# Projection matmuls in the up stage, a later table load and a summed square, earlier splits: one change to a decoder step on eight cores

## The chip, the cores and the metric

One Trainium2 chip, eight cores (two dies of four). Every core runs the same program on its own tokens. The metric is the device time of one execution in microseconds, that of the slowest core. A core has TensorE (PE; its weight loads are listed as PEld), VectorE (DVE), ScalarE (ACT), GpSimd (POOL), SyncE (SP, which here only issues loads), and 16 DMA engines. Cores 0 and 1, 2 and 3, 4 and 5, 6 and 7 are called neighbours here.

## The reference, cut to what matters

One layer of a hybrid decoder. After the mixer groups and the output projection comes the part that the change touches:

```python
def layer_out(h, o_sb, o_cm, p, ...):
    ...
    h = h + o @ w_out
    f = rmsnorm(h, g_ffn)
    h = h + (jax.nn.silu(f @ w_gate) * (f @ w_up)) @ w_down
    h = h + jax.nn.sigmoid(rmsnorm(h, g_ple) @ w_ple_gate) * (p @ w_ple_proj)
    return h
```

`D_MODEL` is 2048, `D_FF` 5632, p has 256 features. There are 512 prompt tokens and 8 sample tokens, so each core has 64 + 1 = 65 tokens (`MINE`) and needs all weights. Everything is float32. `p @ w_ple_proj` depends on inputs alone and on nothing that the layer computes.

## The kernel before

**Weights** come in units of 128 x 2048 float32 (1.049 MB), 206 of them, in the order of the list `UNITS` (lines 66 to 78): the mixer's units, eight units `os` of the output projection, then eleven chunks of four `gate` and four `up` units, 44 `down` units with the two projection units `p` ahead of the last four, and 16 units `ple` (the gate of the input embedding). SyncE issues one load after another (line 471). A load goes into a ring of buffers; `plan_ring` hands buffers out in the order in which they become free, and `release` says when: a split unit once VectorE has split it, a `p` unit once TensorE has done both its groups (`proj_ready`). The wait stands in SyncE's queue ahead of the issue, so what is behind it waits too. The ring has three early buffers, seven late ones and a middle one (slot 10), which is given up from the unit `MIDDLE_UNTIL` on (line 121), since its memory is also that of `proj`.

**Splits.** For precise products a weight is split into a high and a low part. A job is half a unit: ScalarE copies the high part (`split_high`, line 614), VectorE subtracts it (`split_low`, line 861), and TensorE does three products per block (`three`, line 1196). Six jobs have places for their parts, so splits run at most six jobs ahead of TensorE. The 32 jobs of the mixer are counted first, then the feed-forward's from 0: chunk n has jobs 16n to 16n + 15, the first eight for gate, the rest for up.

**Output projection.** TensorE makes 16 tiles of h in four banks; VectorE adds each to h (line 1115), ScalarE squares it (line 776), and after every four tiles both make the parts `f_hi` (line 782) and `f_lo` (line 1122). At the tiles named in `EARLY_FFN` (line 89) both also split one of the first gate jobs, ahead of those parts.

**Feed-forward.** In chunk n TensorE does gate and up, ScalarE the silu at job 12, VectorE the product; TensorE turns the product of the chunk before behind job 7 (line 1478). Then the down stage: 88 jobs into four banks.

**The tail.** ScalarE and VectorE copy the four banks out, TensorE turns them in four groups (line 1526), and then multiplies the two `p` units in four groups of eight matmuls (line 1533), which ScalarE takes into `proj` (line 827). Meanwhile VectorE adds h, multiplies by the gain (line 1162), ScalarE makes `g_hi` (line 822), VectorE `g_lo` (line 1155). ScalarE loads the table for Ln and Exp (line 811) ahead of the g parts, and squares h between two takes of the projection (line 833). VectorE waits for all four takes (line 1167) ahead of its next split. In the last stage, 32 jobs of gate products, TensorE sums the squares with 16 matmuls behind job 2 (line 1563), ScalarE takes the root behind its split of job 8, and each finished group goes through sigmoid, a transposition (line 1541), a product and a sum into y.

Of the kernel before, what the change touches and what calls it, by code (L numbers as in the profile page):

```python
# [62 lines left out]
OC_AFTER = {4: (0,), 5: (2,), 6: (4,), 7: (6,)}  # L63
OC_LAST = 7
SPLIT = [("k", i) for i in range(HEADS)] + [("v", i) for i in range(V_UNITS)]
UNITS = [SPLIT[0], ("q", 0), ("u", 0), SPLIT[1]]
# [7 lines left out]
UNITS += [("os", i) for i in range(KT // 2)]  # L74
for n in range(FFN_CHUNKS):
    UNITS += [("gate", 4 * n + i) for i in range(4)] + [("up", 4 * n + i) for i in range(4)]
UNITS += [("down", i) for i in range(FT - 4)] + [("p", i) for i in range(2)] + [("down", i) for i in range(FT - 4, FT)]
UNITS += [("ple", i) for i in range(KT)]
# [9 lines left out]
JOB_SLOTS = 3  # L88
EARLY_FFN = {9: 0, 10: 1, 13: 2, 14: 3}
FFN_BEFORE = 5  # L90
# [3 lines left out]
GATE_JOBS = CHUNK_JOBS // 2  # L94
UP_JOBS = CHUNK_JOBS * FFN_CHUNKS


# [22 lines left out]
MIDDLE_SLOT = EARLY_SLOTS + LATE_SLOTS  # L120
MIDDLE_FROM, MIDDLE_UNTIL = ("v", 6), ("down", FT - 4)
LATE_JOBS = JOB_SLOTS - 1
# [52 lines left out]
def build(nc, w_units, x_t, x_own, p_t, cache_k, cache_v, page_table, g_mix, g_out, g_ffn, g_ple, g_q, g_k, ln_g,  # L175
          ln_b, w_s_t, b_s, sb_bias, w_s00, b_s0, key_mask, mix_mask, y_t, k_t, v_rows, v_s_t, chunk_v_t):
    with ExitStack() as ctx:
# [3 lines left out]
        def sem(name):  # L181
            return ctx.enter_context(nc.semaphore(name))
# [144 lines left out]
        def block_of(i, b):  # L327
            return unit_slot(i)[:, b * P:(b + 1) * P]
# [62 lines left out]
        def proj_ps(a):  # L391
            return banks[:, a, 0:4 * WIDE].rearrange("p (k n) -> p k n", n=WIDE)

# [6 lines left out]
        def page_slot(n):  # L400
# [42 lines left out]
            "f_hi_done", "f_lo_done", "hidden_hi_done", "hidden_lo_done", "down_done", "down_last"))  # L443
        sig_done, y_done = sem("sig_done"), sem("y_done")

# [147 lines left out]
        def _(act):  # L593
# [178 lines left out]
            for m in range(KT):  # L772
                act.wait_ge(h_done, m + 1)
                if m >= 4:
                    act.wait_ge(h_sq_used, m - 3)
                act.activation(h_sq[:, m % 4, 0:MINE], h[:, m, :], ACT.Square).then_inc(h_sq_done, 1)
                if m in EARLY_FFN:
                    split_high(JOBS + EARLY_FFN[m])
                if m % 4 == 3:
                    part = slice(m - 3, m + 1)  # L780
                    act.wait_ge(hg_done, m + 1)
                    act.activation(f_hi[:, part, :], hg[:, part, :], ACT.Copy).then_inc(f_hi_done, 1)
            split_high(JOBS + FFN_BEFORE - 1)
            act.wait_ge(h_sum_ready, 1)
# [13 lines left out]


            for job in range(FFN_BEFORE, FFN_JOBS + PLE_AHEAD):  # L800
                split_high(JOBS + job)
                n, at = divmod(job, CHUNK_JOBS)
                if at == GATE_JOBS + 4:
                    if n < FFN_CHUNKS:
                        gate(n)
                    if 1 <= n <= FFN_CHUNKS:
                        high_hidden(n - 1)
            for a in range(3):
                act.wait_ge(job_used, JOBS + FFN_JOBS - 1 + a // 2)
                act.activation(down[0:MINE, a * 512:(a + 1) * 512], banks[0:MINE, a, :], ACT.Copy).then_inc(down_done, 1)  # L810
            act.preload_act_table_set("natural_log_exp_and_others")

# [6 lines left out]
            for a in range(GROUPS):  # L819
# [3 lines left out]
                if a < GROUPS - 1:  # L823
                    split_high(PLE_FIRST + PLE_AHEAD + a)
            def take_proj(a):
                act.wait_ge(proj_ready, a + 1)
                act.activation(proj[:, 4 * a:4 * a + 4, :], proj_ps(a)[:, :, 0:MINE], ACT.Copy).then_inc(proj_done, 1)

            take_proj(0)
            take_proj(1)  # L830
            for a in range(GROUPS):
                part = slice(4 * a, 4 * a + 4)
                act.activation(f[:, part, :], h[:, part, :], ACT.Square).then_inc(last_sq_done, 1)
            take_proj(2)
            take_proj(3)
            for job in range(PLE_AHEAD + GROUPS - 1, PLE_JOBS):
# [11 lines left out]
        def _(dve):  # L848
# [263 lines left out]
            for m in range(KT):  # L1112
                dve.wait_ge(os_ready, m + 1)
                dve.wait_ge(oc_taken, KT // 2)
                chained(dve.tensor_tensor(h[:, m, :], h[:, m, :], tile_ps(m), ALU.add), h_done)
                dve.tensor_scalar(hg[:, m, :], h[:, m, :], gain_ffn[:, m:m + 1], None, ALU.mult).then_inc(hg_done, 1)
                if m in EARLY_FFN:
                    split_low(JOBS + EARLY_FFN[m])
                if m % 4 == 3:
                    part = slice(m - 3, m + 1)  # L1120
                    dve.wait_ge(f_hi_done, m // 4 + 1)
                    dve.tensor_tensor(f_lo[:, part, :], hg[:, part, :], f_hi[:, part, :], ALU.subtract).then_inc(f_lo_done, 1)

            def multiply(n):
# [41 lines left out]
            low_g(GROUPS - 1)  # L1166
            dve.wait_ge(proj_done, GROUPS)

            def finish(n):
                dve.wait_ge(sig_turned, n + 1)  # L1170
                tiles = slice(4 * n, 4 * n + 4)
                chained(dve.tensor_tensor(y[:, tiles, :], down_turned_ps(n), proj[:, tiles, :], ALU.mult))
                dve.tensor_tensor(y[:, tiles, :], y[:, tiles, :], h[:, tiles, :], ALU.add).then_inc(y_done, 1)

            for job in range(PLE_AHEAD, PLE_JOBS):
                split_low(PLE_FIRST + job)
                if job >= 14 and job % 8 == 6:
                    finish(job // 8 - 1)
# [4 lines left out]
        def _(pe):  # L1183
# [297 lines left out]


            for job in range(UP_JOBS):
                pe.wait_ge(w_lo_done, JOBS + job + 1)
# [16 lines left out]
                if at == GATE_JOBS - 1 and n:  # L1501
                    turn_hidden(n - 1)


# [16 lines left out]
            for a in range(GROUPS):  # L1521
# [5 lines left out]
                mm.then_inc(down_turned, 1)  # L1527
            for a in range(GROUPS):
                if a % 2 == 0:
                    n = after_load("p", a // 2)  # L1530
                for t in range(4 * a, 4 * a + 4):
                    for k in range(2):
                        mm = pe.matmul(proj_ps(a)[:, t % 4, :], block_of(n, t % 8 * 2 + k), wide(p_wide, k),  # L1533
                                       start=k == 0, stop=k == 1)
                mm.then_inc(proj_ready, 1)

# [7 lines left out]
            for job in range(0, PLE_JOBS, 2):  # L1544
                pe.wait_ge(w_lo_done, PLE_FIRST + job + 2)
                n, at = divmod(job, 8)
                if at == 0:
                    pe.wait_ge(proj_done, n + 1)
                acc = gate_ps(n)[:, at // 4 * 256:(at // 4 + 1) * 256]
# [8 lines left out]
                mm.then_inc(job_used, 2)  # L1558
                if job == 2:
                    pe.wait_ge(last_sq_done, GROUPS)  # L1560
                    pe.wait_ge(final_done, GROUPS)
                    for k in range(KT):
                        mm = pe.matmul(r_own_ps, f[:, k, :], ones[:, 0:1], start=k == 0, stop=k == KT - 1)
                    mm.then_inc(last_sum_ready, 1)
                if n and at == 2:
# [100 lines left out]
```

## Time and profile before

| | us |
|---|---|
| median of 3 runs (888.66 to 946.08) | 889.13 |
| the profiled execution | 889.29 |
| its span, slowest core (1) | 887.6 |
| spans of the eight cores | 877.3 to 887.6 |
| spans of cores 2, 4, 7 | 885.9, 886.9, 886.5 |
| busy on core 1: TensorE, VectorE, ScalarE | 838.3, 519.9, 427.2 |
| HBM read | 229.97 MB |

The span runs from the first to the last instruction of a core. Busy time of TensorE contains overlaps, as its matmuls are pipelined and their ends are modelled. The granted clock is given in parts of full speed: 1.00 is 2.4 GHz, 0.50 is 1.2 GHz. The DMA share is the mean busy share of the core's 16 DMA engines. In the chain of waits, each piece is released by the one before it.

### The profile page before, as it was taken

What the parts mean: (1) busy time and instruction counts of PE and PEld (TensorE: products, weight loads), DVE (VectorE), ACT (ScalarE), POOL (GpSimd) and SP (SyncE); (2) the same over time, 40 slices, a digit from 0 to 9 for tenths busy, and PEclk for the clock granted to TensorE, in tenths of its full rate; (3) what the DMA queues carried; (4) which work ended last, traced back from release to release, by engine and by line L of the source; (5) the groups of instructions that cost most, each with busy time, mean ns of one, the idle gap of its engine ahead of it and who ended that gap; (6) DMA issues with size and microseconds to landing.
All of it is one profiled execution on the core that took longest, in us unless ns stands there. A gap on an engine that the chain in (4) does not pass through costs nothing.

```text
span 887.6 us, 12021 instructions; the slowest of 8 cores (877.3 to 887.6 us)
## 1 busy us (share of the span) xinstructions
PE 838.3 (94%) x5016; PEld 651.7 (73%) x5016; DVE 519.9 (59%) x595; ACT 427.2 (48%) x496; POOL 43.9 (5%) x64
## 2 busy tenths in 40 slices
PE   3979999999999899999999999999997999996998
PEld 3979999999778788899755555555543555543898
DVE  4722222112366423413799899887878787775775
ACT  4621111112432310102787777776666776664674
POOL 4220000000011201000000000000000000000000
PEclk9999999999999999989999999999999999998999
DMA  8683445555233534799899999999999999999791
GB/s 258 218 275 139 152 167 191 191 192 192 97 118 119 196 122 162 255 326 327 284 342 342 346 328 344 340 345 331 344 342 343 335 338 340 346 331 347 267 350 66
DMA packets 36790, 231.82 MB, mean 261 GB/s; under 512 B 5824, under 2 KB 6592, under 8 KB 10496
## 3 DMA queue, kind: packets, MB, share of 16 engines
q1 hardware_dynamic: 33264, 220.00, 72.4%
q0 software_dynamic: 2752, 8.93, 3.0%
q10 hardware_dynamic: 720, 2.12, 0.8%
q8 instruction: 39, 0.64, 0.3%
q14 instruction: 15, 0.12, 0.1%
HBM read 229.97 MB, written 1.07 MB: 260 GB/s over the span
## 4 chain that ended last, share of the span: by engine, by line
PE 69%; DMA 24%; DVE 4%; ACT 2%; issue 1%; SPq 0%; ACTq 0%
PE banks L1196 34%; DMA late_ring<-w_units 13%; PE banks L1224 10%; PE banks L1232 10%; PE banks L1347 6%; DMA ring<-w_units 4%; DMA middle_ring<-w_units 3%; PE banks L1190 2%; DVE splits L861 2%; DMA x_raw<-x_t 2%; PE banks L1387 2%; ACT splits L614 1%; PE banks L1282 1%; PE banks L1533 1%; PE banks L1429 1%
## 5 line engine op out<-in xcount | busy, mean ns | idle before, releaser
L861 DVE TENSOR_TENSOR splits<-late_ring,splits 128x1024 fp32r<-128x1024 f32 x127 | 151.9, 1222 | 31.7 <-ACT splits L614 30.2
L614 ACT ACTIVATE splits<-late_ring 128x1024 fp32r<-128x1024 f32 x127 | 130.5, 1056 | 50.3 <-DMA late_ring<-w_units 27.1
L1196 PE MATMUL banks<-splits,f_hi 128*65 128x512 f32 x472 | 147.9, 394 | 2.4 <-DVE splits L861 2.3
L614 ACT ACTIVATE splits<-ring 128x1024 fp32r<-128x1024 f32 x87 | 90.6, 1054 | 102.6 <-PE banks L1387 72.1
L861 DVE TENSOR_TENSOR splits<-ring,splits 128x1024 fp32r<-128x1024 f32 x87 | 104.9, 1221 | 50.6 <-ACT splits L614 47.4
L1224 PE MATMUL banks<-x_hi,splits 128*128 128x258 f32 x512 | 88.1, 290 | 14.6 <-DVE splits L861 13.9
L1196 PEld LDWEIGHTS banks<-splits,f_hi 128*65 128x65 f32 x472 | 62.7, 136 | 47.7 <-DVE splits L861 6.2
L1232 PE MATMUL banks<-x_mine,ring 128*128 128x112 f32 (+1 forms) x768 | 91.4, 280 | 6.4 <-DMA ring<-w_units 5.8
L1232 PEld LDWEIGHTS banks<-x_mine,ring 128*128 128x128 f32 x768 | 90.0, 197 | 6.7 <-DMA ring<-w_units 6.0
L1196 PE MATMUL banks<-splits,f_lo 128*65 128x512 f32 x236 | 92.8, 393 | 0.0
L861 DVE TENSOR_TENSOR w_lo_late<-late_ring,w_hi_late 128x1024 fp32r<-128x1024 f32 x61 | 73.3, 1222 | 20.8 <-ACT w_hi_late L614 19.5
L1224 PEld LDWEIGHTS banks<-x_hi,splits 128*128 128x128 f32 x512 | 73.3, 193 | 14.8 <-issue 14.8
L1196 PE MATMUL banks<-splits,x_hi 128*128 128x512 f32 x256 | 83.1, 406 | 0.0
L1196 PE MATMUL banks<-splits,hidden_hi 128*65 128x512 f32 x232 | 74.5, 403 | 8.0 <-DVE hidden L1131 6.5
L614 ACT ACTIVATE w_hi_late<-late_ring 128x1024 fp32r<-128x1024 f32 x61 | 63.1, 1056 | 28.9 <-DMA late_ring<-w_units 19.6
L1196 PEld LDWEIGHTS banks<-splits,x_hi 128*128 128x128 f32 x256 | 48.0, 192 | 10.6 <-issue 0.5
L1196 PEld LDWEIGHTS banks<-splits,hidden_hi 128*65 128x65 f32 x232 | 31.2, 138 | 33.5 <-DVE splits L861 12.8
L1224 PE MATMUL banks<-x_lo,splits 128*128 128x258 f32 x256 | 52.3, 286 | 0.0
L1196 PE MATMUL banks<-splits,x_lo 128*128 128x512 f32 x128 | 50.9, 398 | 0.0
L921 DVE SCALAR_TENSOR_TENSOR z<-banks,bias,m_key 128x256 f32<-128x256 f32 x8 | 3.9, 483 | 77.2 <-PE banks L1263 77.2
L1196 PEld LDWEIGHTS banks<-splits,f_lo 128*65 128x65 f32 x236 | 31.9, 135 | 22.4
L1196 PE MATMUL banks<-splits,hidden_lo 128*65 128x512 f32 x116 | 46.3, 399 | 0.0
(230 smaller groups left out, 1204.3 us busy)
## 6 DMA issues: line engine op xcount, KB each, us to landing
late_ring<-w_units SPq DMA_DIRECT2D x102, 1024.0 KB, 26.2
ring<-w_units SPq DMA_DIRECT2D x89, 1024.0 KB, 10.7
middle_ring<-w_units SPq DMA_DIRECT2D x14, 1024.0 KB
x_raw<-x_t SPq DMA_DIRECT2D x4, 516.0 KB, 15.0
x_raw<-x_t ACTq DMA_DIRECT2D x3, 516.0 KB, 13.2
ring<-w_units SPq DMA_DIRECT2D x2, 512.0 KB, 10.2
h<-x_own SPq DMA_DIRECT2D x1, 520.0 KB, 8.7
y_t<-y SPq DMA_DIRECT2D x4, 130.0 KB, 3.0
```

The source lines that it names most:

```text
L614: act.activation(w_high(job), src, ACT.Copy).then_inc(w_hi_done, 1)
L861: dve.tensor_tensor(w_low(job), src, w_high(job), ALU.subtract)\
L921: dve.scalar_tensor_tensor(out=z[:, :, hd, :], in0=z_ps.rearrange("p (c n) -> p c n", n=OWN), scalar=bias[:, hd:hd + 1], in1=m_key[:, :, : ...
L1190: return pe.matmul(dst, ones[:, :], src, start=first, stop=last)
L1196: mm = pe.matmul(acc, s, m, start=first and n == 0, stop=last and n == 2, **kw)
L1224: mm = pe.matmul(k_ps(hd)[:, a, :], w, x[:, k, a * HALF:(a + 1) * HALF], start=k == 0 and n == 0, stop=k == KT - 1 and n == 2)
L1232: mm = pe.matmul(acc, block_of(n, k), moving(k), start=k == 0, stop=k == KT - 1)
L1282: mm = pe.matmul(cum, tri[:, :] if later == c else ones[:, :], soft[:, later, :, :].rearrange("p h n -> p (h n)"), start=later == c, stop= ...
L1347: mm = pe.matmul(acc, block_of(n, t % 2 * HEADS + hd), wide(moving, hd), start=hd == 0, stop=hd == HEADS - 1)
L1387: mm = pe.matmul(vs_ps, xs_pair[:, 2 * k:2 * k + P], w, start=k == 0 and w is w_h, stop=k == KT - 1 and w is w_l)
L1429: mm = pe.matmul(av_ps[:, hd * OWN:(hd + 1) * OWN], v_tok[:, c, hd * P:(hd + 1) * P], z[:, c, hd, :], start=c == 0, stop=c == SLOT_CHUNKS - 1)
L1533: mm = pe.matmul(proj_ps(a)[:, t % 4, :], block_of(n, t % 8 * 2 + k), wide(p_wide, k), start=k == 0, stop=k == 1)
```

## The change

1. `UNITS`: the two `p` units stand ahead of the gate units of chunks 7 and 9, and no longer in the down stage.
2. `project(a)`: TensorE does the projection's four groups behind jobs 3 and 11 of chunks 7 and 9, in banks 5 and 7; ScalarE takes each six jobs later. VectorE waits for a group of it only ahead of the product into y; TensorE waits for it no longer in the last stage.
3. The middle buffer is given up from `("gate", 24)` on, as `proj` is now written in the up stage.
4. The table load stands behind the four squares.
5. The squares are summed over the 16 tiles by one VectorE reduction behind its split of job 4 of the last stage, and TensorE does one matmul on the sum, behind jobs 4 and 5.
6. `EARLY_FFN` names tiles 7, 8, 10 and 12, and the splits stand behind the f parts of the same tile.

```diff
+P_CHUNKS = (7, 9)
 for n in range(FFN_CHUNKS):
+    if n in P_CHUNKS:
+        UNITS.append(("p", P_CHUNKS.index(n)))
     UNITS += [("gate", 4 * n + i) for i in range(4)] + [("up", 4 * n + i) for i in range(4)]
-UNITS += [("down", i) for i in range(FT - 4)] + [("p", i) for i in range(2)] + [("down", i) for i in range(FT - 4, FT)]
+UNITS += [("down", i) for i in range(FT)]
...
-EARLY_FFN = {9: 0, 10: 1, 13: 2, 14: 3}
+EARLY_FFN = {7: 0, 8: 1, 10: 2, 12: 3}
...
+P_AT = {CHUNK_JOBS * n + GATE_JOBS * half + 3: 2 * i + half for i, n in enumerate(P_CHUNKS) for half in range(2)}
+TAKE_P = {job + 6: a for job, a in P_AT.items()}
...
-MIDDLE_FROM, MIDDLE_UNTIL = ("v", 6), ("down", FT - 4)
+MIDDLE_FROM, MIDDLE_UNTIL = ("v", 6), ("gate", 24)
...
         def proj_ps(a):
-            return banks[:, a, 0:4 * WIDE].rearrange("p (k n) -> p k n", n=WIDE)
+            return banks[:, 5 + 2 * (a % 2), 0:4 * WIDE].rearrange("p (k n) -> p k n", n=WIDE)
...
                 act.activation(h_sq[:, m % 4, 0:MINE], h[:, m, :], ACT.Square).then_inc(h_sq_done, 1)
-                if m in EARLY_FFN:
-                    split_high(JOBS + EARLY_FFN[m])
                 if m % 4 == 3:
                     part = slice(m - 3, m + 1)
                     act.wait_ge(hg_done, m + 1)
                     act.activation(f_hi[:, part, :], hg[:, part, :], ACT.Copy).then_inc(f_hi_done, 1)
+                if m in EARLY_FFN:
+                    split_high(JOBS + EARLY_FFN[m])
...
             for job in range(FFN_BEFORE, FFN_JOBS + PLE_AHEAD):
                 split_high(JOBS + job)
+                if job in TAKE_P:
+                    take_proj(TAKE_P[job])
...
-            act.preload_act_table_set("natural_log_exp_and_others")
...
-            take_proj(0)
-            take_proj(1)
             for a in range(GROUPS):
                 part = slice(4 * a, 4 * a + 4)
                 act.activation(f[:, part, :], h[:, part, :], ACT.Square).then_inc(last_sq_done, 1)
-            take_proj(2)
-            take_proj(3)
+            act.preload_act_table_set("natural_log_exp_and_others")
...
             low_g(GROUPS - 1)
-            dve.wait_ge(proj_done, GROUPS)
...
             for job in range(PLE_AHEAD, PLE_JOBS):
                 split_low(PLE_FIRST + job)
+                if job == 4:
+                    dve.wait_ge(last_sq_done, GROUPS)
+                    dve.tensor_reduce(cm_tmp_wide[:, 0:MINE], f[:, :, :].rearrange("p k n -> p n k"), AXIS.X, ALU.add)\
+                        .then_inc(last_added, 1)
...
+            def project(a):
+
+                n = after_load("p", a // 2)
+                if a >= 2:
+                    pe.wait_ge(proj_done, a - 1)
+                for t in range(4 * a, 4 * a + 4):
+                    for k in range(2):
+                        mm = pe.matmul(proj_ps(a)[:, t % 4, :], block_of(n, t % 8 * 2 + k), wide(p_wide, k),
+                                       start=k == 0, stop=k == 1)
+                mm.then_inc(proj_ready, 1)
...
                 if at == GATE_JOBS - 1 and n:
                     turn_hidden(n - 1)
+                if job in P_AT:
+                    project(P_AT[job])
...
-                if job == 2:
-                    pe.wait_ge(last_sq_done, GROUPS)
-                    pe.wait_ge(final_done, GROUPS)
-                    for k in range(KT):
-                        mm = pe.matmul(r_own_ps, f[:, k, :], ones[:, 0:1], start=k == 0, stop=k == KT - 1)
-                    mm.then_inc(last_sum_ready, 1)
+                if job == 4:
+                    pe.wait_ge(last_added, 1)
+                    pe.matmul(r_own_ps, cm_tmp_wide[:, 0:MINE], ones[:, 0:1], start=True, stop=True)\
+                        .then_inc(last_sum_ready, 1)
```

## Rows read from the trace of the kernel before

**Rows 1.** Busy us by stretch, core 1: length, engines with (instructions), clock, DMA share, GB/s.

```profile
432.00:575.00 143.00, 143.00 (x639) 84.67 (x638) 129.87 (x116) 115.63 (x118) 0.00 (x0) 1.00 1.00 338
575.00:803.00 228.00, 216.76 (x927) 122.74 (x926) 180.01 (x159) 153.19 (x157) 0.00 (x0) 0.99 1.00 339
823.00:834.00 11.00, 9.07 (x85) 8.67 (x84) 7.05 (x15) 10.23 (x20) 0.00 (x0) 1.00 0.56 202
```

**Rows 2.** Chain of waits of core 1, 815 to 850 us: start, duration, what.

```profile
814.81 8.59 PE banks L1196 x37
...
824.77 7.20 PE banks L1533 x64
...
832.41 1.24 DVE splits L861
...
833.70 7.37 PE banks L1196 x48
841.07 1.84 PE banks L1563 x32
```

**Rows 3.** Timeline of VectorE, core 1, g parts: start, duration, instruction, idle before.

```profile
824.47 0.43 DVE L1162 TENSOR_TENSOR y<-h,gain_ple 128x260 f32<-128x260 f32 x1
...
829.55 0.43 DVE L1155 TENSOR_TENSOR g_lo<-y,g_hi 128x260 fp32r<-128x260 f32 x1 [0.83 <-ACT g_hi L822]
```

**Rows 4.** Timeline of ScalarE and TensorE, core 1, in and behind the down stage.

```profile
798.52 2.01 ACT L614 ACTIVATE splits<-late_ring 128x1024 fp32r<-128x1024 f32 x2 [1.05 <-DMA late_ring<-w_units]
...
803.49 0.40 PE L1196 MATMUL banks<-splits,hidden_lo 128*65 128x512 f32 x1
...
816.89 2.01 ACT L614 ACTIVATE w_hi_late<-ring 128x1024 fp32r<-128x1024 f32 x2 [0.66 <-DMA ring<-w_units]
...
824.03 1.28 ACT L811 ACT_TABLE_LOAD   x1
```

**Rows 5.** Groups by form, VectorE: the only kind of reduction in the kernel.

```profile
L965 DVE TENSOR_REDUCE z_s<-pages 128x8 f32<-128x1024 f32 x8 | 9.8, 1220 | 0.3
```

**Rows 6.** Waits of SyncE, 790 to 888 us: total us, times, longest.

```profile
SPq L471 <- PE banks L1533: 29.3, 2, 26.1
```

**Rows 7.** Timeline of TensorE and ScalarE, core 1, chunks 7 to 10.

```profile
596.71 0.65 PE L1196 MATMUL banks<-splits,f_hi 128*65 128x512 f32 x2
...
606.00 2.01 ACT L614 ACTIVATE w_hi_late<-late_ring 128x1024 fp32r<-128x1024 f32 x2 [1.59 <-DMA late_ring<-w_units]
608.84 2.01 ACT L614 ACTIVATE splits<-late_ring 128x1024 fp32r<-128x1024 f32 x2 [0.83 <-DMA late_ring<-w_units]
...
649.69 2.01 ACT L614 ACTIVATE splits<-middle_ring 128x1024 fp32r<-128x1024 f32 x2 [0.35 <-DMA middle_ring<-w_units]
...
662.64 2.01 ACT L614 ACTIVATE w_hi_late<-late_ring 128x1024 fp32r<-128x1024 f32 x2 [1.52 <-DMA late_ring<-w_units]
```

**Rows 8.** Loads issued at 420.5 and 828.4 us: time from issue to landing.

```profile
DMA to landing us min/median/max: 5.6/5.6/5.6
...
DMA to landing us min/median/max: 6.3/6.3/6.3
```

**Rows 9.** Core 4: its span, timeline in chunk 7, chain of waits in the tail.

```profile
core 4 of [0, 1, 2, 3, 4, 5, 6, 7], span 886.9 us
...
598.71 0.65 PE L1196 MATMUL banks<-splits,f_hi 128*65 128x512 f32 x2
...
610.04 2.01 ACT L614 ACTIVATE splits<-late_ring 128x1024 fp32r<-128x1024 f32 x2 [0.41 <-DMA late_ring<-w_units]
...
834.62 5.86 PE banks L1196 x48
```

**Rows 10.** Busy us by stretch as in rows 1: core 1 twice, core 0 once.

```profile
819.00:825.00 6.00, 5.81 (x39) 3.89 (x38) 4.12 (x7) 3.70 (x5) 0.00 (x0) 1.00 0.99 410
834.00:837.00 3.00, 3.00 (x17) 3.00 (x16) 3.00 (x4) 0.28 (x1) 0.00 (x0) 0.51 0.99 303
...
818.00:824.00 6.00, 6.00 (x58) 6.00 (x56) 4.40 (x11) 5.99 (x12) 0.00 (x0) 1.00 0.35 112
```

More of the change, by code:

```diff
@@ L443, in build @@
             "f_hi_done", "f_lo_done", "hidden_hi_done", "hidden_lo_done", "down_done", "down_last"))
-        sig_done, y_done = sem("sig_done"), sem("y_done")
+        sig_done, y_done, last_added = sem("sig_done"), sem("y_done"), sem("last_added")
         job_used = sem("job_used")
@@ L797, in high_hidden, with take_proj @@
                                ACT.Copy).then_inc(hidden_hi_done, 1)
+            def take_proj(a):
+                act.wait_ge(proj_ready, a + 1)
+                act.activation(proj[:, 4 * a:4 * a + 4, :], proj_ps(a)[:, :, 0:MINE], ACT.Copy).then_inc(proj_done, 1)
             for job in range(FFN_BEFORE, FFN_JOBS + PLE_AHEAD):
                 split_high(JOBS + job)
+                if job in TAKE_P:
+                    take_proj(TAKE_P[job])
                 n, at = divmod(job, CHUNK_JOBS)
@@ L824, in _ @@
                     split_high(PLE_FIRST + PLE_AHEAD + a)
-            def take_proj(a):
-                act.wait_ge(proj_ready, a + 1)
-                act.activation(proj[:, 4 * a:4 * a + 4, :], proj_ps(a)[:, :, 0:MINE], ACT.Copy).then_inc(proj_done, 1)
-            take_proj(0)
-            take_proj(1)
             for a in range(GROUPS):
@@ L1116, in _ @@
                 dve.tensor_scalar(hg[:, m, :], h[:, m, :], gain_ffn[:, m:m + 1], None, ALU.mult).then_inc(hg_done, 1)
-                if m in EARLY_FFN:
-                    split_low(JOBS + EARLY_FFN[m])
                 if m % 4 == 3:
@@ L1122, in _ @@
                     dve.tensor_tensor(f_lo[:, part, :], hg[:, part, :], f_hi[:, part, :], ALU.subtract).then_inc(f_lo_done, 1)
+                if m in EARLY_FFN:
+                    split_low(JOBS + EARLY_FFN[m])
             def multiply(n):
@@ L1166, in _ @@
             low_g(GROUPS - 1)
-            dve.wait_ge(proj_done, GROUPS)
             def finish(n):
                 dve.wait_ge(sig_turned, n + 1)
+                dve.wait_ge(proj_done, n + 1)
                 tiles = slice(4 * n, 4 * n + 4)
@@ L1527, in _ @@
                 mm.then_inc(down_turned, 1)
[L1528 to L1535, printed above, removed]
             def turn_sig(n):
@@ L1546, in _ @@
                 n, at = divmod(job, 8)
-                if at == 0:
-                    pe.wait_ge(proj_done, n + 1)
                 acc = gate_ps(n)[:, at // 4 * 256:(at // 4 + 1) * 256]
```

## Prediction, made before the changed kernel was run

> **What bounds the kernel now.** I read the busy time by stage first. From 432 to 575 us TensorE is busy all the time, and the loads are too: the core's 16 DMA engines have a busy share of 1.00 at 338 GB/s. From 575 to 803 us the DMA share is still 1.00 at 339 GB/s, while TensorE has 11 us without work. So from about 575 us to the end of the down stage the weight loads set the pace. One unit is 1.049 MB, 3.1 us at that rate. Only from 823 to 834 us does the DMA share fall, to 0.56 [rows 1]. This gives the two rules for what follows: work taken off an engine before 575 us, or between 575 us and the last down unit, is worth nothing so long as the loads do not pause, and each microsecond of pause in the loads is lost. After the last down unit the chain of waits counts.
>
> That chain is short [rows 2]. The down stage ends at 823.4, the four groups of the projection take 7.20 us of TensorE, ScalarE takes the last of them out at 832.0, VectorE then splits (1.24 us, at 832.41) and TensorE's gate products for the input embedding start at 833.70. Two 24-matmul jobs later the 16 matmuls that sum the squares take 1.84 us. From there to the end TensorE works without a gap.
>
> **The tail, part by part.** (a) *The projection leaves the tail.* VectorE today has its last `g_lo` ready at 829.98 (829.55 + 0.43) [rows 3], but waits for `proj_done`, so its split of the second job starts at 832.41. Without that wait it starts where the `g_lo` ends: 2.4 us off the path, not 7.2, since the g parts run beside the projection.
> (b) *The table load.* Today it runs from 824.03 to 825.31 ahead of the first `g_hi` [rows 4], whose input is ready at 824.90 (824.47 + 0.43) [rows 3]. Moved away it gives 0.4 us. In its new place, after the squares, it stands beside TensorE's first four gate jobs, which take at least 5.86 us [rows 2, 9]. A second automatic load for the squares would cost 1.28 us in the same cover, so I count nothing; if that cover were gone, it would be 1.3 us.
> (c) *The sum of squares.* 32 matmul pieces (16 matmuls in two passes) of 1.84 us become one matmul, 2 pieces: 1.7 us off the path. VectorE gets a reduction over 1040 elements. The nearest row is a reduction of 1024 elements, 1.22 us [rows 5], but that one reads neighbours and this one reads with a step of 65 elements. So 1.2 to 2.4 us; I take 1.2 by that row. VectorE's splits of the fifth and sixth jobs (1.2 us each) follow the splits of the first four, so the sixth is ready some 8 us after `g_lo`, and TensorE wants it after 1.3 + 5.9 to 7.4 us: at 1.2 us this is level, at 2.4 us up to 1 us is lost. The Trainium skill (SBUF — State Buffer, section on Door 1, the note on cachelines) says that reads which move to a new 16-byte line each time lose bandwidth, which would speak for the upper of the two. No row here shows a strided reduction. Behind the sum, ScalarE's root now has one pair of jobs (2.8 us) of cover where it had two; the root itself, a high split (1.0, half of 2.01 [rows 4]) and a low split (1.24 [rows 2]) are about 3 us by estimate, so I count 0.2 us lost.
> (d) *The two projection units leave the down stage's end.* They stand ahead of the last four down units in the load order, and TensorE stands idle for them. After that it works off four units back to back and ends behind the loads. In the paced stretch before, TensorE ends a unit 5.4 us after ScalarE starts to split it (798.52 to 803.89); the last down unit's split starts at 816.89 [rows 4], so the stage could end at 822.3 and not at 823.4 [rows 2]: 1.1 us (0 to 1.5).
> (e) *The clock.* On core 1 the first 48 gate matmuls took 7.37 us, on core 4 5.86 us [rows 2, 9]: the granted clock fell to 0.51 on core 1 [rows 10], after 1.7 us in which TensorE did nothing. In the new order TensorE has nothing for about 6 us between the transposes and the first gate product, so I take 7.37 us on every core. That costs core 1 nothing and core 4 1.5 us.
> Sum of the tail: core 1 gains 2.4 + 0.4 + 1.7 + 1.1 - 0.2 = 5.4 us, core 4 gains 3.9 us.
>
> **The up stage, where the projection goes.** Its 64 pieces (1.8 us for each group of 16, by the 7.20 us above) and four copies of some 0.4 us are hidden: TensorE needs 2.77 us for a unit (12 matmuls at 0.231 us, by 8.59 us for 37 [rows 2]) that takes 3.1 us to arrive. The units' own 6.2 us of transfer only move. The ring loses its eleventh buffer from chunk 7 on; a load waits in the queue behind eight or nine others, so one less changes nothing by itself.
>
> What is not hidden is SyncE's queue. It issues in order, and a projection unit's buffer is free only with `proj_ready`, after both its groups. Today the same wait stands in the tail: SyncE spent 29.3 us on it [rows 6], and that is the dip of the DMA share from 823 to 834 [rows 1]. There it is harmless. In the new order the first projection unit is load 112, and with ten buffers load 122 takes its buffer; it waits for TensorE to finish job 11 of chunk 7 and a group behind it, and nine loads behind it wait too. When load 121 has landed, nothing is under way. By the rows of core 1 [rows 7]: job 8 of chunk 7 starts at 596.71; add the group behind job 3 (1.8), four jobs of 1.385 (5.5) and the second group (1.8): `proj_ready` at 605.85. A load issued into an empty queue lands 5.6 to 6.3 us later [rows 8]: 611.5 to 612.2. Load 122 is split at 608.84 today. So all later loads are 2.6 to 3.3 us late, I take 3.0. On core 4 job 8 starts at 598.71 and load 122 is split at 610.04 [rows 9]: 598.71 + 9.15 + 6.0 - 610.04 = 3.8 us.
> The second unit is load 129, and load 139 waits for job 11 of chunk 9. By then TensorE follows the loads: it ends the unit of jobs 10 and 11 (load 135) 5.4 us after 649.69, plus about 1.0 us for the group behind job 3 that is not yet made up (1.8 + 0.4 for the transposes, less 0.3 us a unit over four units), plus 1.8 for the second group, plus 6.0 to land: 663.9, against 662.64 [rows 7]. That is 1.2 us late; 0 if TensorE is in step, 2.7 if its clock falls while the second projection unit arrives.
> Sum: 4.2 us on core 1, 5.0 on core 4. Some comes back. While the neighbour, core 0, had its dip in the tail (0.35 busy from 818 to 824), core 1 moved 410 GB/s from 819 to 825, against 339 before [rows 1, 10]. The pauses of a neighbour (about 5 us) at that ratio give 1.0 us. Net: 3.2 and 4.0 us. The Trainium skill (HBM Reference, Specifications) has two cores sharing one memory at about 358 GB/s each and one alone at about 425; by these figures 0.9 us would come back.
>
> **The early splits.** They release the first gate buffer sooner, but its successor stands in SyncE's queue behind a load that waits for the last output tile, so nothing is issued sooner. A low split (1.24 us [rows 2]) now stands ahead of h's additions for tiles 8, 9, 11 and 13 instead of 10, 11, 14 and 15, and two in a row put an addition back by up to 2.5 us; TensorE comes back to the bank three tiles later, and a tile is eight matmuls of the projection's size, 1.8 us. So 0 us on the path; if an addition held a tile up after all, at most the 2.5 us of two splits would be lost, once, and they are in C's bound.
>
> **The sum.** Core 1: 887.6 + 3.2 - 5.4 = 885.4. Core 4: 886.9 [rows 9] + 4.0 - 3.9 = 887.0. The slowest core sets the time: 887.0, and 1.7 us lie around the span in the profiled execution (889.29 against 887.6): 888.7. That execution is 0.16 us above the median of the runs, so I say 888.5.
>
> **Rivals.**
> A, the forecast, chance 0.45: the tail's gain is given back by two pauses of the loads. 888.5, own range 886.5 to 890.
> B, 0.25: the pauses are not there or under 1.5 us, because TensorE is further ahead in chunks 7 and 9 or the queue has more under way than I count. For it: `proj_ready` and the landing of load 121 are within 0.2 us of each other on core 1 (605.85, 606.00). Then 887.0 - 2.5 to 4.0, time 884.5 to 886; with a clock that stays at its upper level (2.4 GHz) at the start of the gate products, 1.5 less, 883.
> C, the other side, 0.20: the pauses are larger. One mechanism, load 122's and load 139's wait for `proj_ready`. From 4 us net on core 4 it takes back all that the tail gives. If the clock drops to 1.2 GHz ahead of a group (1.5 us each time, by 7.37 against 5.86) and the neighbour gives nothing back (1.0), it is 8 us: 891 to 892.5.
> D, 0.10: the last stage becomes bound by loads. TensorE would start 4 us earlier, and a load took 3.46 us at the 303 GB/s seen from 834 to 837 [rows 10]. Fifteen loads behind the first at 820.7 end at 872.6 and the last pair is split at 874.9; TensorE wants it at 872.1. That is 2.8 us more: 891.3. Against it: at 339 GB/s the last pair is ready 3 us early.
> The early splits and the table's place doing nothing is part of each.
>
> **Range and chances.** 883.5 to 891.5 leaves out the ends of B and C, under 2 in 10. 2% is 18 us, and about that is what a measurement of this kernel can tell from no change; no case reaches it. Faster by over 2%: 0.01, within 2%: 0.98, slower by over 2%: 0.01.
>
> **What would show it.** Right: DMA share with two dips of some 2 to 4 us near 606 and 664, none from 823 to 834; SyncE waiting on the projection's matmuls for two long waits; gate products starting some 7.5 us after the end of the down stage instead of 10.3, at 1.2 GHz at first; one short matmul in place of 1.84 us; the end of the down stage 2 to 3 us later than now. Wrong: a DMA share of 1.00 through chunks 7 to 9 (then B), a down stage over 4 us later (C), TensorE waiting for loads after 850 us (D). I would be wrong altogether if the loads' rate itself changed, or if load waits did not add up one to one at the end of the down stage.

## The result, and the profile after

| | us |
|---|---|
| time before, median of 8 runs on the same chip | 889.14 |
| time after, median of 8 runs (890.24 to 894.52) | 892.2 |
| ratio after to before, 95% interval | 1.0041 (1.0025 to 1.0057) |
| the profiled execution of after | 890.24 |
| its span, slowest core (4); the eight cores | 888.5; 877.0 to 888.5 |

By 2% this is the same; by its interval the changed kernel is slower, by 0.41%, 3.7 us. My 888.5 is 3.7 us under it, and the range ended at 891.5.

The tail did what it was to do. These are rows of the chain of waits on core 4, from the last `g_lo` on (start, duration, what):

```profile
834.29 0.43 DVE g_lo L1158
834.72 1.15 DVE splits L864
835.87 0.04 issue
835.91 10.34 PE banks L1203 x72
846.25 0.08 PE banks L1571 x2
...
849.24 5.86 PE banks L1203 x48
```

VectorE goes from the last `g_lo` straight to its split, where it waited 2.4 us for the projection before [rows 2, 3]. The sum of squares is one matmul of 0.08 us instead of 1.84 us. The projection stands in chunks 7 and 9, and there the loads now pause. Core 4, busy time by stretch, columns as in rows 1:

```profile
600.00:604.00 4.00, 4.00 (x23) 2.73 (x22) 3.26 (x4) 3.83 (x6) 0.00 (x0) 1.00 0.71 301
604.00:608.00 4.00, 4.00 (x24) 2.77 (x23) 4.00 (x4) 2.28 (x3) 0.00 (x0) 1.00 0.10 33
...
612.00:624.00 12.00, 10.81 (x47) 5.50 (x44) 8.78 (x8) 7.31 (x8) 0.00 (x0) 1.00 0.99 306
656.00:660.00 4.00, 4.00 (x26) 2.94 (x24) 2.85 (x4) 3.46 (x6) 0.00 (x0) 1.00 0.84 352
660.00:664.00 4.00, 4.00 (x21) 2.53 (x21) 3.91 (x4) 3.13 (x4) 0.00 (x0) 1.00 0.35 113
...
823.00:834.00 11.00, 6.72 (x39) 3.96 (x36) 8.68 (x16) 8.15 (x13) 0.00 (x0) 0.95 1.00 337
```

The second column from the right is the DMA share: two dips, near 606 and 662 us, and none from 823 to 834, where it was 0.56 on core 1 [rows 1]. The waits of SyncE on core 4 (total us, times, longest) name the cause, the projection's matmuls:

```profile
SPq L476 <- PE banks L1497: 49.9, 2, 25.5
```

The timelines of SyncE and of ScalarE on core 4 show both ends of it. After each wait, 25.5 and 24.4 us long, ten loads are issued in a row, from 605.10 and from 660.56 us on, and a split waits for the first of them until 611.28 and 667.14.

```profile
605.10 1.28 SPq L476 DMA_DIRECT2D ring<-w_units  x3
606.42 5.08 SPq L476 DMA_DIRECT2D late_ring<-w_units  x7
...
660.56 2.00 SPq L476 DMA_DIRECT2D late_ring<-w_units  x3
662.60 1.75 SPq L476 DMA_DIRECT2D ring<-w_units  x3
664.40 2.22 SPq L476 DMA_DIRECT2D late_ring<-w_units  x4
```

```profile
604.19 2.01 ACT L619 ACTIVATE splits<-late_ring 128x1024 fp32r<-128x1024 f32 x2 [0.36 <-DMA late_ring<-w_units]
...
611.28 2.01 ACT L619 ACTIVATE w_hi_late<-ring 128x1024 fp32r<-128x1024 f32 x2 [4.81 <-DMA ring<-w_units]
614.80 2.01 ACT L619 ACTIVATE splits<-ring 128x1024 fp32r<-128x1024 f32 x2 [1.51 <-DMA ring<-w_units]
...
652.42 2.01 ACT L619 ACTIVATE w_hi_late<-late_ring 128x1024 fp32r<-128x1024 f32 x2 [0.87 <-DMA late_ring<-w_units]
...
661.29 2.01 ACT L619 ACTIVATE w_hi_late<-late_ring 128x1024 fp32r<-128x1024 f32 x2 [0.44 <-DMA late_ring<-w_units]
...
667.14 2.01 ACT L619 ACTIVATE splits<-late_ring 128x1024 fp32r<-128x1024 f32 x2 [3.57 <-DMA late_ring<-w_units]
```

So the rows show the forecast mechanism. Open were its size, and what each part of the tail is worth. Theory Q: the wait of SyncE's queue for `proj_ready` takes what the tail gives, microsecond for microsecond of idle DMA engines. Rival B: the pauses are not what sets the time; TensorE's extra work in the up stage, or something in the tail, is.

### The profile page after: what moved, and what is told of

Read it like the earlier page. It is cut to its first block, busy times and chain, and to the rows that moved or that the text cites. A ratio compares the mean times of both kernels' runs of the same rounds, so it can differ in the third digit from the quotient of the medians.

```text
span 888.5 us, 11963 instructions; the slowest of 8 cores (877.0 to 888.5 us)
## 1 busy us (share of the span) xinstructions
PE 836.4 (94%) x4986; PEld 647.6 (73%) x4986; DVE 521.2 (59%) x596; ACT 426.5 (48%) x496; POOL 43.9 (5%) x64
## 4 chain that ended last, share of the span: by engine, by line
PE 70%; DMA 23%; DVE 4%; ACT 2%; issue 1%; SPq 0%; ACTq 0%; DVEq 0%
PE banks L1203 37%; DMA late_ring<-w_units 18%; PE banks L1231 9%; PE banks L1239 9%; PE banks L1354 7%; DMA ring<-w_units 4%; PE banks L1197 2%; DVE splits L864 2%; PE banks L1394 2%; ACT splits L619 1%; PE banks L1289 1%; DVE w_lo_late L864 1%; PE banks L1436 1%; PE banks L1270 1%; DMA pages<-cache_k,rows 1%
## 5 line engine op out<-in xcount | busy, mean ns | idle before, releaser
L864 DVE TENSOR_TENSOR splits<-late_ring,splits 128x1024 fp32r<-128x1024 f32 x132 | 158.0, 1222 | 45.7 <-ACT splits L619 44.0
L619 ACT ACTIVATE splits<-late_ring 128x1024 fp32r<-128x1024 f32 x132 | 136.1, 1055 | 59.2 <-DMA late_ring<-w_units 37.2
L619 ACT ACTIVATE splits<-ring 128x1024 fp32r<-128x1024 f32 x92 | 95.0, 1054 | 106.2 <-PE banks L1394 73.4
L864 DVE TENSOR_TENSOR splits<-ring,splits 128x1024 fp32r<-128x1024 f32 x92 | 110.6, 1221 | 47.0 <-ACT splits L619 46.2
L864 DVE TENSOR_TENSOR w_lo_late<-late_ring,w_hi_late 128x1024 fp32r<-128x1024 f32 x66 | 79.2, 1222 | 11.5 <-ACT w_hi_late L619 10.1
L1231 PEld LDWEIGHTS banks<-x_hi,splits 128*128 128x128 f32 x512 | 73.0, 192 | 15.4 <-issue 14.9
L619 ACT ACTIVATE w_hi_late<-late_ring 128x1024 fp32r<-128x1024 f32 x66 | 68.1, 1056 | 21.3 <-DMA late_ring<-w_units 12.4
L1231 PE MATMUL banks<-x_lo,splits 128*128 128x258 f32 x256 | 52.3, 286 | 0.0
L1203 PE MATMUL banks<-w_hi_late,f_hi 128*65 128x512 f32 x116 | 46.0, 397 | 1.2 <-DVE w_lo_late L864 1.2
## 6 DMA issues: line engine op xcount, KB each, us to landing
middle_ring<-w_units SPq DMA_DIRECT2D x7, 1024.0 KB, 12.6
x_raw<-x_t SPq DMA_DIRECT2D x4, 516.0 KB, 14.7
```

The source lines that it names most:

```text
L619: act.activation(w_high(job), src, ACT.Copy).then_inc(w_hi_done, 1)
L864: dve.tensor_tensor(w_low(job), src, w_high(job), ALU.subtract)\
L1203: mm = pe.matmul(acc, s, m, start=first and n == 0, stop=last and n == 2, **kw)
L1231: mm = pe.matmul(k_ps(hd)[:, a, :], w, x[:, k, a * HALF:(a + 1) * HALF], start=k == 0 and n == 0, stop=k == KT - 1 and n == 2)
```

## Experiments: the up stage

Ratios are to the kernel before, each measured on the same chip as the kernel it is compared with. Kernels of different calls are compared by these ratios.

**Both groups together.** The second group of each unit stands behind job 4 instead of 11, so `proj_ready` comes seven jobs sooner. TensorE's work is the same.

```diff
-P_AT = {CHUNK_JOBS * n + GATE_JOBS * half + 3: 2 * i + half for i, n in enumerate(P_CHUNKS) for half in range(2)}
+P_AT = {CHUNK_JOBS * n + half + 3: 2 * i + half for i, n in enumerate(P_CHUNKS) for half in range(2)}
```

> The changed kernel with one thing moved: the second projection group stands behind job 4 of its chunk, not behind job 11, so a projection unit's buffer is free about 7 jobs (9.7 us) sooner; all else as changed. Theory Q (SyncE's queue waits for proj_ready, the loads run dry, and that is what the change costs): proj_ready comes some 9 us ahead of the landing of loads 121 and 138, DMA share 1.00 in chunks 7 to 9, the down stage ends 5 to 6 us sooner, time 886 to 887.5. Theory B (ten buffers instead of eleven, or the projection's work in the up stage, slow the loads): the order of two groups changes nothing, 891 to 892.

Measured: 889.17 us against 891.68 before, ratio 0.9961 (0.9947 to 0.9974). That is 0.80% of 889, 7.1 us (1.9 either way), less than the change, and more than the 5 to 6 us that I wrote down. Core 4, busy time by stretch, and its wait of SyncE:

```profile
604.00:608.00 4.00, 4.00 (x19) 2.33 (x18) 3.66 (x4) 2.86 (x3) 0.00 (x0) 1.00 1.00 346
...
660.00:664.00 4.00, 4.00 (x19) 2.40 (x18) 2.54 (x3) 2.81 (x4) 0.00 (x0) 1.00 1.01 334
```

```profile
SPq L476 <- PE banks L1497: 32.6, 2, 17.0
```

The dips are gone, though SyncE still waits 17.0 us for the projection. A wait of that length is covered by the nine loads under way; one of 25.5 us is not. Rival B falls: moving 1.8 us of TensorE work by seven jobs, with nothing added or left out, gives the 7.1 us.

**The move alone.** The kernel before with only the projection moved; the table load, the sum of squares and the splits as before.

```diff
-EARLY_FFN = {7: 0, 8: 1, 10: 2, 12: 3}
+EARLY_FFN = {9: 0, 10: 1, 13: 2, 14: 3}
...
-                    pe.matmul(r_own_ps, cm_tmp_wide[:, 0:MINE], ones[:, 0:1], start=True, stop=True)\
+                    for k in range(KT):
+                        mm = pe.matmul(r_own_ps, f[:, k, :], ones[:, 0:1], start=k == 0, stop=k == KT - 1)
```

> The kernel before with only the projection moved (units in chunks 7 and 9, groups behind jobs 3 and 11, ten buffers); table load, sum of squares and early splits as before. Theory Q: both pauses are there, and the tail gains the 2.4 us of VectorE's wait but not 0.4 for the table: 891.5 to 893, 0 to 1 us above the changed kernel. Theory B: the same time. If the early splits or the new sum are what makes the changed kernel slow, this one is at 888 or below.

Measured: 896.75 us, ratio 1.0041 (1.0024 to 1.0058), the same ratio as the whole change. Its pauses are those of the change too: 4.2 and 3.3 us of idle DMA engines, as the mean of the eight cores. So the loss stands with the move. Two ratios with these intervals can't show a difference under some 2 us, so this run doesn't price the tail edits; the stretches in the next section do.

**The second group two jobs later**, behind job 13.

```diff
-P_AT = {CHUNK_JOBS * n + GATE_JOBS * half + 3: 2 * i + half for i, n in enumerate(P_CHUNKS) for half in range(2)}
+P_AT = {CHUNK_JOBS * n + 10 * half + 3: 2 * i + half for i, n in enumerate(P_CHUNKS) for half in range(2)}
```

> The changed kernel with the second projection group of each unit two jobs later (behind job 13 of chunks 7 and 9 instead of job 11). Two jobs are 2.8 us of TensorE, and proj_ready, for which SyncE's queue waits, comes that much later both times. Theory Q (the time behind the projection's move is lost in this wait): both pauses of the loads grow by 2.8 us, from 4.2 and 3.3 us of idle DMA engines (mean over the cores, 590 to 615 and 645 to 672 us) to about 7 and 6, and the time by 5 to 5.6 us over the changed kernel: 1.009 to 1.011 of the kernel before. Rival B (the place of the groups does not set the loads' pace; the units' transfer or TensorE's extra work does): as the changed kernel, 1.004.

Measured: 901.66 us against 891.21, ratio 1.0107 (1.009 to 1.0124): 0.66%, 5.9 us, over the change, as theory Q has it.

**Together in chunk 7 alone**; chunk 9 as changed.

```diff
-P_AT = {CHUNK_JOBS * n + GATE_JOBS * half + 3: 2 * i + half for i, n in enumerate(P_CHUNKS) for half in range(2)}
+P_AT = {CHUNK_JOBS * n + (1 if n == P_CHUNKS[0] else GATE_JOBS) * half + 3: 2 * i + half for i, n in enumerate(P_CHUNKS) for half in range(2)}
```

> The changed kernel with the two groups behind jobs 3 and 4 in chunk 7 alone; chunk 9 as changed (jobs 3 and 11). Prices the two waits apart. By the idle of the DMA engines in the changed kernel (4.2 us for the first, 3.3 us for the second) theory Q expects 4.2 us less than the changed kernel, a ratio of 0.999 to 1.000 to the kernel before, with the second pause still there at 3.3 us or somewhat more. By my prediction's terms (3.0 to 3.8 us for the first and 1.2 for the second) the second pause is under 2 us and the time within 1 us of the kernel that has both groups together (0.997). If the waits do not set the time: 1.004.

Measured: 892.19 us, ratio 1.001 (0.9996 to 1.0024), 1 to 2 us above the 0.999 to 1.000 that I wrote down. The second pause is longer when the first is gone. Core 4 in the stretches of the two pauses, first in the change, then with chunk 7 together, then two jobs later:

```profile
590.00:615.00 25.00, 24.75 (x127) 15.99 (x127) 17.44 (x16) 15.14 (x19) 0.00 (x0) 1.00 0.81 287
645.00:672.00 27.00, 26.26 (x134) 16.93 (x133) 20.42 (x19) 17.90 (x21) 0.00 (x0) 1.00 0.87 311
```

```profile
590.00:615.00 25.00, 25.00 (x117) 15.12 (x116) 19.85 (x19) 17.23 (x20) 0.00 (x0) 1.00 1.00 328
645.00:672.00 27.00, 27.00 (x130) 16.77 (x129) 20.66 (x20) 17.47 (x21) 0.00 (x0) 1.00 0.85 297
```

```profile
590.00:615.00 25.00, 25.00 (x130) 16.37 (x129) 18.09 (x17) 15.06 (x17) 0.00 (x0) 1.00 0.72 263
645.00:672.00 27.00, 26.24 (x127) 16.99 (x128) 21.81 (x20) 17.57 (x20) 0.00 (x0) 0.94 0.74 274
```

From such rows of all eight cores, one less the DMA share, times the 25 and 27 us, gives the idle time of the DMA engines. The time is the ratio's difference to the first row's, times 889 us:

| kernel | idle, chunk 7 | idle, chunk 9 | both, over the first row | ratio | time over the first row |
|---|---|---|---|---|---|
| together | 0.1 | 0.1 | 0 | 0.9961 | 0 |
| together in chunk 7 | 0.1 | 4.2 | 4.1 | 1.001 | 4.4 |
| the change | 4.3 | 3.3 | 7.4 | 1.0041 | 7.1 |
| two jobs later | 6.2 | 6.6 | 12.6 | 1.0107 | 13.0 |

Over four kernels the time follows the idle time of the loads one to one, as far as this can be told: a difference of two of these ratios is open by 1.7 to 1.9 us either way, and the idle time is that of one execution each. Two other counts give somewhat less than one to one. On the four cores that end last in each kernel, which set the time, the idle over the first row is 4.9, 8.1 and 13.9 us. And from the landing of load 110 to that of load 188 the change takes 247.1 us and the kernel before, on the same chip, 241.5 (means of the eight cores): 5.5 us for 7.4 us of idle, where kernels without pauses spread from 240.7 to 243.9. So a return of 1 us is neither shown nor excluded.

**Early splits alone**, on the kernel before.

```diff
-EARLY_FFN = {9: 0, 10: 1, 13: 2, 14: 3}
+EARLY_FFN = {7: 0, 8: 1, 10: 2, 12: 3}
```

> The kernel before with only the early splits changed (tiles 7, 8, 10, 12, behind the f parts). My step: nothing, 889, as the loads set the pace from the last output tile on. Rival: the later additions of h hold a tile or a load up, 890 to 891; or the loads start sooner, 887.

Measured: 891.06 us, ratio 0.9994 (0.9982 to 1.0007): nothing, as forecast.

## Experiments: the tail

**Table load and sum alone**, on the kernel before: the table load behind the last squares, and VectorE's reduction behind the split of job 4, with one matmul.

```diff
+                if job == 4:
+                    dve.wait_ge(last_sq_done, GROUPS)
+                    dve.tensor_reduce(cm_tmp_wide[:, 0:MINE], f[:, :, :].rearrange("p k n -> p n k"), AXIS.X, ALU.add)\
```

> The kernel before with only the table load moved behind the squares and the last take of the projection, and the squares summed by VectorE. The projection stays in the tail. By my step (c) 1.7 us less for the matmuls, less 0.2 for the root; the table load's 0.4 us is hidden by the wait for the projection, and the load now stands ahead of the fifth split: 887 to 888. Rival: the gain is nil, since what the 16 matmuls took TensorE takes at the lower clock or waits for ScalarE: 889.

Measured: 893.03 us, ratio 0.9999 (0.9987 to 1.0011): no gain, where I had 1.5 us. Its cores show two cases. On core 0, which had the full clock, TensorE (timeline) waits behind the reduction for the split of job 5:

```profile
838.94 0.33 PE L1200 MATMUL banks<-w_hi_late,g_hi 128*65 128x256 f32 x1 [0.72 <-DVE w_lo_late L861]
```

On cores 1, 2 and 4 the granted clock was 0.79 in the first 8 us of gate products; TensorE is then too slow to meet that wait, and the gain shows. The next three kernels take the two causes apart. All have both groups together.

**TensorE kept busy, 16 matmuls for the sum.** 24 matmuls whose result nobody reads fill TensorE's empty stretch between the transposes and the first gate product.

```diff
                 mm.then_inc(down_turned, 1)
+            for _ in range(24):
+                pe.matmul(banks[:, 0, 0:P], ones[:, :], ones[:, :], start=True, stop=True)
```

> The kernel with both groups together (e1_together), and between the transposes of the down stage and the first gate product 24 matmuls of ones by ones into a bank that is overwritten later (48 pieces, about 6 us of TensorE, nothing reads them), so that TensorE is busy where it now has nothing to do; the sum of squares is TensorE's 16 matmuls again, as before. If the idle stretch is what lowers the clock, the first 48 gate products take 5.86 us on every core, and the end of the first pair of jobs comes 1.9 us sooner; the 16 matmuls cost 1.84 us: the same time as e1_together, 0.996. If the clock falls all the same: 1.8 us more than e1_together, 0.998.

Measured: 887.99 us against 891.21, ratio 0.996 (0.9942 to 0.9977), as written down for a clock that stays up. All eight cores kept the clock at 1.00.

**TensorE kept busy, reduction behind job 5.**

```diff
-                if job == 4:
+                if job == 5:
                     dve.wait_ge(last_sq_done, GROUPS)
```

> As the kernel before it in this list, with the 24 extra matmuls, but the squares summed by VectorE, whose reduction (2.05 us) stands behind the split of job 5 and not of job 4. With the clock kept up, TensorE in the tail-only kernel waited 0.7 us for the split of job 5 behind the reduction; one split later TensorE should wait 0.2 us at most. Expected: 1.6 to 1.9 us less than e1_together, 0.994, and 1.84 us less than the kernel with the 16 matmuls. If the reduction's place is no limit or the clock falls all the same: as e1_together, 0.996.

Measured: 886.28 us against 891.21, ratio 0.9943 (0.9926 to 0.996). This is the lowest ratio of the study, 5.1 us under the kernel before and 8.7 us under the change. The granted clock on core 4, first in the change, then here (busy time by stretch):

```profile
832.00:836.00 4.00, 0.09 (x1) 0.09 (x2) 3.14 (x7) 3.98 (x9) 0.00 (x0) 0.60 1.02 363
836.00:840.00 4.00, 4.00 (x21) 4.00 (x22) 4.00 (x4) 2.81 (x3) 0.00 (x0) 0.54 1.00 338
```

```profile
828.00:831.00 3.00, 2.75 (x25) 2.56 (x23) 2.14 (x5) 2.98 (x9) 0.00 (x0) 1.00 1.02 336
831.00:835.00 4.00, 3.62 (x31) 3.62 (x32) 4.00 (x5) 3.76 (x4) 0.00 (x0) 1.00 1.03 352
```

In the change TensorE has one instruction from 832 to 836, and the clock falls toward 1.2 GHz (0.54) for the first gate products; with the extra matmuls it stays at 2.4 GHz.

**TensorE kept busy, reduction behind job 4**, where the change has it.

```diff
-                if job == 5:
+                if job == 4:
                     dve.wait_ge(last_sq_done, GROUPS)
```

> As e8_clock_red5, but with VectorE's reduction behind the split of job 4, where the change puts it. At the clock's upper level the split of job 5 comes after the reduction (2.05 us) later than TensorE wants it. Expected from the cores of e3_tail_only with the full clock: TensorE waits about 0.7 us for the split of job 5 and the stretch from the first gate product to the end of the span is 0.7 to 0.9 us longer than in e8_clock_red5; ratio 0.995. If the reduction's place costs nothing, both kernels show the same stretch and 0.994.

Measured: 884.95 us against 889.09, ratio 0.9954 (0.9937 to 0.9971). The ratio doesn't separate it from the one before, the timeline does. These are a row of TensorE's timeline on core 4, and rows of the chain of waits on the same core:

```profile
835.98 0.34 PE L1203 MATMUL banks<-w_hi_late,g_hi 128*65 128x256 f32 x1 [0.69 <-DVE w_lo_late L864]
```

```profile
832.79 2.01 DVE cm_tmp L1182
834.80 1.14 DVE w_lo_late L864
...
839.64 1.07 ACT splits L619
840.71 0.02 issue
840.73 1.24 DVE splits L864
```

TensorE waits 0.69 us for the split behind the reduction. The stretch from the first gate product to the end of the span is 51.9 us, 1.0 us more than with the reduction behind job 5, where I had 0.7 to 0.9. With the reduction behind job 5, core 3 has no such gap. Its first gate product starts at 822.7 (815.3 for the last down copy and 7.4), the first six jobs and the matmul of the sum are done 8.8 us later, which is their work at the full clock (six by 1.46), and the chain goes on with the next six in one piece:

```profile
831.48 8.65 PE banks L1203 x72
```

**The tail edits on the kernel before, reduction behind job 5**: the tail-alone kernel with

```diff
-                if job == 4:
+                if job == 5:
                     dve.wait_ge(last_sq_done, GROUPS)
```

> The kernel before with the table load moved and the squares summed by VectorE (e3_tail_only), but with the reduction behind the split of job 5. In e3_tail_only the cores with the full clock took 51.9 us from the first gate product to the end of the span, against 52.2 before, and the cores whose clock fell 52.4 against 53.9. Expected: 51.2 us or less on the cores with the full clock and 52.4 on the others; the time 0 to 1 us under the kernel before, ratio 0.999 to 1.000. If something else than the reduction's place holds TensorE up, 51.9 again.

Measured: 888.79 us against 889.09, ratio 0.9996 (0.9984 to 1.0008). No core's clock fell here, so only the first of the two numbers can be judged: 51.0 us, against at most 51.2.

Over all these, the stretch from the first gate product to the end of the span, worked out for each of the eight cores from its timeline and span, with the granted clock in the first 8 us:

| sum of squares | clock 1.00 | clock lower |
|---|---|---|
| 16 matmuls | before 52.2 to 52.3 (5 cores); early splits alone 52.2 to 52.4 (7); kept busy 52.3 (8) | before 53.9 to 54.1 (3 cores); early splits alone 53.9 (1); move alone 53.8 to 54.9 (8) |
| reduction behind job 4 | tail alone 51.9 (5); kept busy 51.9 to 52.1 (8) | tail alone 52.4 to 52.5 (3); the change 52.2 to 53.5 (8) |
| reduction behind job 5 | 50.9 to 51.0 (16 cores of two kernels) | not run |

At the full clock the edit of the sum is worth 0.4 us as written and 1.4 us with the reduction one job later. At the lower clock it is worth 1.4 us as written (move alone, mean 54.4; the change, mean 53.0).

## Why the prediction was wrong

The failed step is the sum of the up stage: two pauses of the loads at 3.8 and 1.2 us on core 4, 5.0 gross, less 1.0 given back by the neighbour, 4.0 net. Measured they cost 7.1 us of time (1.9 either way, the change against the together kernel), with 7.4 us of idle DMA engines as the mean of the cores. Core 4 by itself has 0.19 of 25 us and 0.13 of 27, 8.3 us. This is 3.1 of the 3.7 us that the forecast missed.

- **The second pause was mis-sized most**: 1.2 us by my sum. The engines stand idle for 3.3 us in it (3.5 on core 4), and the kernel with this pause alone lost 4.4 us (1.7 either way). The way to `proj_ready` was right: I took 8.2 us from the split of jobs 10 and 11, which starts at 652.42 in the trace, and SyncE issues at 660.56, 8.1 us on. The load then landed in 6.6 us, not 6.0. What was wrong is what I held this against. I took core 1's row, where load 139 is split 12.95 us behind load 135. In the kernel before, core 4 has the two landings 11.5 us apart, and in the change 14.7: load 139 is 3.2 us late there. The mean of the cores is 14.9 against 12.8, 2.1 us late, so even by this measure, which is smaller than the idle time, 1.2 was too little. With chunk 7 free of its pause the idle in the second is 4.2 us. Why it grows was not followed up.
- **The first pause** was nearly right on core 4: 3.8 us forecast. Load 121 is split at 604.19 and load 122 at 611.28, 7.1 us apart where a unit takes 3.1, so it comes 4.0 us late, issued 6.2 us before. The idle time is 4.8 us on core 4, and 4.3 as the mean of the cores.
- **The 1.0 us given back by the neighbour** can't be told from nothing. The rate does rise while a neighbour pauses: core 4 moved 301 GB/s in the stretch of 4 us at a share of 0.71, which is 424 for a full one. But behind the pause it falls. From 612 to 624 us, at a share near 1.00, the eight cores moved 301 to 316 GB/s (core 4 306), and in the kernel before 326 to 337 (core 4 329), which takes 0.8 us back. Why was not tried. By the figures of the Trainium skill (HBM Reference, Specifications) I had, as an estimate, 0.9 us coming back. The 424 agrees with the page's figure of about 425 for a core that streams alone; whether 0.9 us of it reaches the kernel's time, no run here shows.

The other steps:

- **(a) and (b), the projection and the table out of the chain**: 2.8 us forecast. From the last copy of `down` to the first gate product it was 10.3 us on every core and is 7.4 to 7.7, mean 7.4: 2.9 us. Without the table's move (the move alone) it is 7.7, so the table is worth 0.3 of it. Right.
- **(c) the sum**: 1.7 less 0.2 us. Right in the change itself (1.4), but only since the clock is low there; the reduction takes 2.05 us, near the upper of my bounds, as the Trainium skill's note on reads that change their line each time (SBUF — State Buffer, Door 1) had it, and at the full clock it costs TensorE 0.7 us. My "up to 1 us lost at 2.4" was the right bound, and 1.2 us the wrong choice. As a step by itself, on the kernel before, it missed: 0 measured for 1.5.
- **(d) the end of the down stage**: 1.1 us. On core 0 of the change the last down unit's split starts at 821.36 and ScalarE's last copy of `down` at 826.8, 5.4 us on, against 6.5 us on core 1 before (816.89 to 823.4). Right.
- **(e) the clock**: it fell on all eight cores, as forecast, since TensorE is idle ahead of the gate products. I took 1.5 us for it. With the 16 matmuls on both sides the fall costs 2.1 us (54.4 against 52.3, means), 0.6 more than that.
- **Early splits 0, ten buffers 0**: nothing against it; a share of 1.00 with ten buffers in the together kernel speaks for the second. The buffer edit was not run by itself.
- **Rivals.** The result lies where C was, 891 to 892.5, by its larger pauses. But C wanted a lower clock ahead of a group, and on core 4 the clock is 1.00 from 596 to 668 us, as on the other three cores that end last. (On cores 1, 3, 5 and 6 it was 0.50 for 3.4 us near 631 to 635, ahead of a group, so that part of C was there, but not where the time is set.) C's other part, no return from the neighbour, stays open. That the time lies in C's range is in part luck. B is refuted for the change, and is what the together kernel does. D did not show: the stretch to the end of the span is 53.0 us, and 54.4 with the 16 matmuls, no longer than the low clock makes it.

The tail sum by itself was good: without pauses I had 3.9 us on core 4, the together kernel gains 0.39%, 3.5 us (1.2 either way).

Two limits remain. The tail edits with the reduction behind job 5 shorten the stretch behind the down stage by 1.9 us on the kernel before (52.9 to 51.0, means). Of this 1.4 us is the edit, and the rest is that no core's clock happened to fall in that execution. Its ratio shows 0.4 us, with 1.1 either way, which just reaches 1.4 and does not show it. And the loads from 425 to 575 us, ahead of all that was changed but the early splits, ran at 335 to 338 GB/s (means of the cores) from kernel to kernel, some 1.4 us, which hides smaller effects.

## What to carry to other kernels

A load whose buffer is released late holds up every load behind it in the same in-order queue, and once the queue is dry nearly all of the idle time is lost. When a step moves into a stretch that is paced by loads, let it release its buffer as soon as it can: here a wait of 17 us was free and one of 25 us was not. An edit that shortens one engine's part is worth its gain only at the clock and beside the neighbours it will really have: price the instruction that takes its place behind the engine that must do it, and look at what the idle time ahead does to TensorE's clock.

## What the runs showed of the hardware

- VectorE's reduction of 1040 elements with a step of 65 took 2.0 to 2.1 us, against 1.22 us for 1024 neighbours [rows 5].
- TensorE's clock after an idle stretch: behind 1.7 us without work it fell on 3, 3, 1 and 0 of 8 cores in four kernels with the same order ahead of it (before, tail alone, early splits alone, tail with the reduction behind job 5); with the 6 us of the change it fell on 8 of 8. 24 matmuls of no use in the gap kept it at 2.4 GHz on 24 of 24 cores, in three kernels, and gave some 2 us of the stretch (move alone 54.4, kept busy 52.3, both with the 16 matmuls).
- Behind a pause of the loads, ten of them issued in a row ran at 301 to 316 GB/s for 12 us at a full DMA share on all eight cores, against 326 to 337 in the same stretch of the kernel before.
- While its neighbour paused, a core moved up to 432 GB/s (core 1 of the change, 604 to 608 us), against some 339.
